# GpSimd's order in phase 1 of a hybrid attention and recurrence layer: where the scaling of the normed LRU rows stands

## What was changed

In GpSimd's program the instruction of `scaled(p - 1, 256)`, with its two waits, moves from between the second and the third bf16 copy to between the second and the third square of the decay. Nothing else changes; the same instructions run, with the same shapes.

```diff
                         to_bf16(p, 0)
                         to_bf16(p, 1)
+                        to_bf16(p, 2)
+                        to_bf16(p, 3)
+                        asquare(p, 0)
+                        asquare(p, 1)
                         if p >= 1:
                             scaled(p - 1, 256)
-                        to_bf16(p, 2)
-                        to_bf16(p, 3)
-                        for c in range(4):
-                            asquare(p, c)
+                        asquare(p, 2)
+                        asquare(p, 3)
                     scaled(NP - 1, 256)
                     scaled(NP, NH)
```

## What the kernel has to compute

```python
h = rmsnorm(x, norm1_g[l]) * (1.0 + sc1) + sh1
z = h @ w_in[l]
q, k, v, xr, gr = jnp.split(z, [...], axis=-1)
q = rmsnorm(q.reshape(B, S, ATTN_HEADS, HEAD_DIM), q_norm_g[l])
k = rmsnorm(k.reshape(B, S, ATTN_HEADS, HEAD_DIM), k_norm_g[l])
attn = moba_attention(q, k, v)
xr = causal_dwconv(xr, lru_conv_w[l], lru_conv_b[l])      # width 4
lru = rg_lru(xr, ...) * jax.nn.gelu(gr)
mix = jnp.concatenate([rmsnorm(lru, lru_out_g[l]), rmsnorm(attn, attn_out_g[l])], axis=-1)
x = x + g1 * (mix @ w_out[l])
# then the channel sub-layer: up-projection, conv, SiLU product, down-projection

def rg_lru(xb, w_a, b_a, w_x, b_x, lam):
    r = sigmoid(einsum(xh, w_a) + b_a)
    i = sigmoid(einsum(xh, w_x) + b_x)
    a = exp(-LRU_C * r * softplus(-lam))
    u = sqrt(1 - a * a) * (i * xb)
    # h[t] = a[t] * h[t-1] + u[t], by an associative scan
```

## The kernel as it stood

| what | value |
| --- | --- |
| time, median of 2 runs | 3160.03 us (3143.99 to 3176.07) |
| the profiled execution's own time | 3143.89 us |
| its span, slowest core | 3141.6 us (cores 3126.1 to 3141.6) |
| busy over the whole span | PE 2732.7 us, ScalarE (ACT) 2307.9, VectorE (DVE) 1666.6, GpSimd (POOL) 697.3 |
| busy from 331 to 375 us, in phase 1 | of 44 us: ACT 39.51, DVE 35.70, PE 31.95, POOL 17.04 |
| `scaled`, L1008, 243 to 646 us | 9 instructions of 128x1024, 2786 ns each |

### One profiled run, no edit

How to read it: one execution, slowest core, us unless ns; L and a number is a source line. 1 busy time by engine, 2 the same in 40 slices (tenths; PEclk the granted TensorE clock), 3 DMA queues, 4 the chain that set the end, 5 groups by cost and what they waited for, 6 DMA issues and landing times. The chain is left out here.

```text
span 3141.6 us, 76075 instructions; the slowest of 8 cores (3126.1 to 3141.6 us)
## 1 busy us (share of the span) xinstructions
PE 2732.7 (87%) x26151; PEld 1796.4 (57%) x26151; DVE 1666.6 (53%) x3846; ACT 2307.9 (73%) x3398; POOL 697.3 (22%) x830
## 2 busy tenths in 40 slices
PE   6677777788639999998999999599999999999998
PEld 2344344444326666666666666366666666666665
DVE  2778877878714233312211113366666666666665
ACT  2888988888629999999999999355555555555554
POOL 0434435344301000111100001022222222222222
PEclk9999999978869999999999999799999999999999
DMA  9322122321163324345221113202111111211100
GB/s 283 111 91 90 62 85 73 86 86 35 35 127 98 77 71 103 116 103 139 78 47 30 28 49 118 61 27 66 38 38 38 38 38 38 64 49 38 38 15 28
DMA packets 156226, 222.59 MB, mean 71 GB/s; under 512 B 11344, under 2 KB 120528, under 8 KB 154512
## 3 DMA queue, kind: packets, MB, share of 16 engines
q1 hardware_dynamic: 149056, 208.33, 23.2%
q0 software_dynamic: 4352, 8.46, 1.0%
q10 hardware_dynamic: 2448, 0.94, 0.1%
HBM read 165.14 MB, written 52.58 MB: 69 GB/s over the span
## 5 line engine op out<-in xcount | busy, mean ns | idle before, releaser
L1249 ACT ACTIVATE PP<-SB 128x1024 bf16<-128x1024 f32 (+1 forms) x1104 | 1008.5, 1103 | 62.0 <-PE SB L1190 48.7
L1596 ACT ACTIVATE ACC<-PU,FCB,FCW 128x256 f32<-128x256 f32 x704 | 394.8, 563 | 519.8 <-PE PU L1505 518.2
L1505 PE MATMUL PU<-HT,WUP 128*128 128x258 bf16 x5632 | 718.6, 274 | 13.5 <-DVE ACC L1678 6.7
L1505 PEld LDWEIGHTS PU<-HT,WUP 128*128 128x128 bf16 x5632 | 537.6, 98 | 210.1 <-issue 61.1
L1190 PE MATMUL SB<-HEAD 96*128 96x256 bf16 x4096 | 639.4, 276 | 10.4 <-issue 10.4
L1673 DVE SCALAR_TENSOR_TENSOR ACC<-PU,FCW,ACC 128x256 f32<-128x256 f32 x704 | 339.8, 483 | 353.5 <-ACT ACC L1596 353.0
L1223 PE MATMUL OB<-HEAD,PP 128*128 128x65 bf16 x8576 | 450.0, 194 | 39.6 <-issue 8.0
L1223 PEld LDWEIGHTS OB<-HEAD,PP 128*128 128x128 bf16 x8576 | 360.3, 98 | 195.6 <-issue 180.2
L1750 POOL TENSOR_TENSOR ACTT<-ACC 128x256 bf16<-128x256 f32 x352 | 256.7, 729 | 855.5 <-ACT ACC L1600 853.1
L1276 DVE RECIPROCAL RD<-OB 128x2 f32<-128x2 f32 x128 | 21.8, 170 | 655.0 <-PE OB L1223 654.5
L1190 PEld LDWEIGHTS SB<-HEAD 96*128 96x128 bf16 x4096 | 329.4, 98 | 40.6 <-issue 8.8
(11 more groups left out here) (200 smaller groups left out, 3143.0 us busy)
## 6 DMA issues: line engine op xcount, KB each, us to landing
X<-xs SPq DMA_DIRECT2D x16, 2048.0 KB, 10.4
STG<-w_up SPq DMA_DIRECT2D x22, 1024.0 KB, 5.6
STG<-w_ada SPq DMA_DIRECT2D x16, 1024.0 KB, 8.3
XD<-xs SPq DMA_DIRECT2D x16, 1024.0 KB, 5.9
out<-XD SPq DMA_DIRECT2D x16, 1024.0 KB, 5.1
STG<-w_down SPq DMA_DIRECT2D x11, 1024.0 KB, 4.9
GT<-w_in SPq DMA_DIRECT2D x8, 1024.0 KB, 15.0
KT_s<-KT SPq DMA_DIRECT2D x16, 512.0 KB, 2.9
```

The costliest lines, as they stand in the source:

```text
L1249: e.activation(out=PP[n % 4][:, 0:w], in_=SB[n % 3][:, 0:w], func=AF.Exp, scale=0.125).then_inc(p_ok, 1)
L1505: ins = e.matmul(PU[n % 3][:, 0:258], lhsT=WUP[:, kc, lo:lo + 128], rhs=HT3[q % 2][:, kc, :], start=kc == 0, stop=kc == 7)
L1596: e.activation(out=ACC[k % 3][:, half, :], in_=PU[n % 3][:, 0:256], func=AF.Identity, scale=FCW[:, mm, 0:1], bias=FCB[:, mm:mm + 1]).then_ ...
```

## Forecast, written ahead of the run

ScalarE was taken as phase 1's fullest engine, waiting on a chain through convolution, bf16 copy, R2 and value tile 3. 15 passes x 2.3 us = 35 us off 3144 gave 3109, predicted as 3110 us, range 3092 to 3138.

## Measured

The edit saved 1.4% of the run time.

The kernel after the change took 3104.31 us (median of 11 runs; the profiled execution 3100.59) against 3148.84 us for the kernel before (median of 10 runs, measured beside it). The ratio of after to before is 0.9862, with a 95% interval of 0.9835 to 0.989: faster by 1.4%, about 43 us (1.1 to 1.65%). The forecast was 3110 us, 3092 to 3138, which is inside. In some executions the cores of a die are granted a lower clock and the time is some per cent longer; the ratios leave these out, so where a median stands beside a ratio, the ratio is the measurement.

What follows compares the result with a forecast made beforehand.

Steps and rivals of the forecast that it cites:

- The first term: Phase 1, VectorE's convolution: with the scaling gone the held instruction takes 0.77 us, copies, R2 and value tile 3 come 2.06 us earlier.
- a wait of 2.78 us that could take it up: Phase 1, ScalarE waiting for TensorE before emptying value tile 3: 2.78 us, said to absorb all 2.06 us.
- The second term: Phase 1, value tile 3 on TensorE: 3.62 us against value tile 2's 2.27; less idle time returns 0.25 us a pass.
- nothing on the path: The scaling's new place, near 641.5 to 644.3 us: VectorE's next evacuation loses 0.6 us, which TensorE doesn't need yet.
- the clock term: Value tile 3 on TensorE, about half the rate for a part: 0.25 us a pass counted as regained with less idle time.
- The feared way to the other side: Scaling holds off the transposes' evacuation or gate instructions by 2.8 us, squares delay the root: 0.5 us lost a pass, 3152 us.

## Review

### Why the prediction was right in direction and size, and which of its terms missed

The main cause is the one that was forecast. Before the change GpSimd's scaling (128x1024, two float32 inputs in SBUF, 2.78 us) ran beside the second half of the convolution on VectorE, and one convolution instruction was held for as long: 2.84 us where it takes 0.74 alone. It ended 0.55 us after the scaling. Moved behind the second decay square, the scaling meets no convolution instruction, and the second half takes 4.73 us instead of 6.83. Two runs show that this is the cause and not the order as such. With a copy of the scaling put back at the old place, and the real one left at the new, the held instruction was back at 2.85 us and a pass at full clock at 47.70 us, just as before the change. With a memset of 2.34 us at the old place, which keeps GpSimd as busy but reads nothing, the convolution instructions beside it took 0.74 us and the kernel had a ratio of 0.9877 to before, as the changed kernel has (0.9862).

The convolution instruction reads two tensors in SBUF, XR and XC, and the scaling reads T1 and RS. The Trainium skill, SBUF — State Buffer, "Who interferes with whom", says that a VectorE instruction with two SBUF inputs contends with a GpSimd instruction that reads SBUF and not with one that only writes it, and that the second to issue waits for the first to end. The trace agrees: 2.83 to 2.85 us beside the scaling, 0.74 us beside the memset.

The first term, 2.06 us a pass taken as a whole to the end, was 2.10 us at its source and 1.82 us where it left ScalarE. Its 0.77 us for a free instruction came from reading the median of twelve (774 ns) as the length of eleven of them. The instruction alone takes 0.74 us, and in the pass that was read five of the twelve took 0.81 to 1.21 us, beside other GpSimd instructions that read SBUF: 1.06 and 1.09 us beside two of the bf16 copies, up to 1.21 beside the folds of the block means. These smaller holds were there before and are there after the change. The prediction gave ScalarE a wait of 2.78 us that could take it up. That number came from a pass with part of its time at the lower clock; in a pass at full clock ScalarE's waits there are 0.50 and 1.09 us. Once they are gone ScalarE runs without gaps there, and 0.28 us of the 2.10 can't be passed on.

The second term, 0.25 us a pass for a steadier clock, was small and had the wrong basis. Take the mean pass less the pass at full clock, and leave out the last pass, which is 2 to 3 us shorter than the others in every kernel here. The lower clock then cost 48.31 - 47.70 = 0.61 us a pass before and 45.68 - 45.13 = 0.55 after: under 0.1 us of gain. In the row that the prediction rested on, value tile 3 did take 3.62 us, with a mean granted clock of 0.81 from 600 to 644 us, that is partly at 1.2 GHz; with 2.4 GHz granted it takes 1.89 us before and after. Over all cores value tile 3 took longer than that in 36 of 84 passes before and in none of 84 after. But as many passes as before had a stretch of lower clock (41 of 96, and 38), only elsewhere in the pass.

What the prediction called nothing was the second largest term: 0.75 us a pass. The prediction took the new place of the scaling as "nothing on the path": it asked only what the scaling would hold off there, and not what it would push back. There it delays the third and fourth decay squares by about a quarter of a microsecond. Before, the fourth square had begun 0.15 us ahead of VectorE's first instruction of the gelu gate (`tensor_scalar`, L864), which was held to 1.17 us, and ScalarE waited 1.01 us for its product. After, the gate instruction begins 0.10 us ahead of the fourth square and takes 0.43, and now the square is the longer one, 1.22 us instead of 1.04. This collision is not one of two inputs: L864 has a single tensor in SBUF as its input, and the runs show that it is held beside a square, but not why. Two runs show what the gate instruction is worth. With the scaling ahead of all squares, the instruction was at 1.17 us again and a pass at full clock took 45.90 us, 0.77 more than after the change. With the scaling at its old place and only the two squares made to wait for the gate instruction, it took 0.43 us and a pass at full clock 46.99, 0.71 less than before. The terms close on the pass: 2.10 - 0.28 + 0.75 = 2.57 us, which is 47.70 - 45.13. The two parts aren't independent: with the copy of the scaling at the old place the real scaling, still at the new one, ended before ScalarE had the input of the third square, the squares ran on time, and L864 was at 1.17 us.

The step that failed is thus the sum of a pass: 2.3 us forecast against 2.68 in the means, with the gate instruction missing and the first and the clock term too large. That 2.3 is so near 2.68 is in part luck, as the 0.24 us too much in the first term and the nearly 0.2 too much in the clock's make up for over half of the missing 0.75. Over 15 passes that is 35 us forecast against 40. By the ratio the whole gain is about 43 us, with an interval of about 35 to 52.

The feared way to the other side, that the scaling would hold off the evacuation of the transposes by its full length on the chain, did not come, nor did the 0.6 us that the prediction let this evacuation lose off the path: L761 took 0.98 to 1.00 us for its pair in the kernel after, as before. Its large input is in PSUM. By the same section of the Trainium skill's page SBUF — State Buffer, an instruction with at most one SBUF input, outside the modes that use both ports, does not contend with GpSimd; the trace agrees, as the second L761 of the pair began 0.05 us after the scaling and took 0.54 us, as the first and as those with no scaling beside them did.

What stays open: why the kernel with the scaling ahead of all squares, and the one with only the squares late, had lower clock in so many more of their passes: 78 and 87 of 96, against 41 in the kernel after. By the reckoning above it cost them 1.21 and 0.95 us a pass, against 0.55. The runs show that it costs most of the gain of the second part when that is made alone, and not what sets it off.

### What to carry to other kernels

An instruction whose longest case is far over its median, and as long as what another engine runs at that moment, is likely held and not slow: look at the minimum, median and maximum of a line, and find its partner in the timeline. When an instruction is moved off such a collision, go through both of its new neighbourhoods, what it will hold off and what it will push back, since a shift of a quarter of a microsecond decided here between 0.43 and 1.17 us. A median is not the length of a free instruction: take the minimum. Take durations and waits for a sum from a pass at full granted clock, and price the clock from the mean pass less the full-clock pass.

### What the runs showed of the hardware

- Beside a GpSimd instruction with two float32 SBUF inputs (2.78 us), a VectorE instruction with two SBUF inputs took 2.83 to 2.85 us instead of 0.74, in each of 112 cases. GpSimd was longer too: the same scaling took 2.78 us at the old place and 2.36 at the new one, both in one kernel.
- A GpSimd memset of 128x2700 bf16 took 2.34 us, and the 328 convolution instructions that began beside one took 735 to 743 ns.
- A GpSimd copy of 128x512 float32 to bf16, with one SBUF input, holds the same VectorE instruction too, in most passes: 1.06 and 1.09 us instead of 0.74.
- A VectorE `tensor_scalar` of 128x512 float32 in SBUF took 0.42 us free and 1.17 us when a GpSimd square of 1.04 us had begun 0.15 us ahead of it. With the order turned, by 0.10 us, it took 0.43 and the square 1.22. The VectorE instruction can get in between two GpSimd instructions that follow each other without a gap.
- The work that is there in a kernel doesn't tell its granted clock: with the scaling's place as the only difference, 41 or 78 of 96 passes had a stretch at the lower clock, which cost 0.55 us or 1.21 us a pass.
